# RWKV chunk stage: the masked copies of all five levels made by VectorE in place of GpSimd

## What was changed

VectorE makes the masked copies, in two operations per parity: the copy of the first level (128x256), then those of the other four levels in one operation (128x1024). They stand behind the masking of both parities and ahead of the copy of the preceding tile's results. GpSimd keeps the decayed keys only. TensorE waits for the count that fits the new order.

```diff
+                def mask_levels(i, par):
+
+                    dve.wait_ge(s.nt_masked, i * 2 + par + 1)
+                    for first, n in ((0, 1), (1, 4)):
+                        dve.tensor_tensor(nl[:, first:first + n, par, :, :], spread(nt[:, i % 2, par, 0, :, :], 1, n),
+                                          spread(g.cst[:, O_LM + 64 * (first + 1):O_LM + 64 * (first + 1 + n)].rearrange(
+                                              "p (l n) -> p l n", l=n), 2, 4), ALU.mult).then_inc(s.levels, 1)
+
...
                 for i in range(NT):
                     mask_nt(i, 0)
                     mask_nt(i, 1)
+                    mask_levels(i, 0)
+                    mask_levels(i, 1)
                     if i:
                         keep_tag(i - 1)
                     mask_t1_lb(i, 0)
...
                 hats(0)
-                for i in range(NT):
-                    for lv in range(5):
-                        for par in range(2):
-                            if lv == 0:
-                                pool.wait_ge(s.nt_masked, i * 2 + par + 1)
-                            pool.tensor_tensor(nl[:, lv, par, :, :], nt[:, i % 2, par, 0, :, :],
-                                               spread(lm[lv + 1], 1, 4), ALU.mult).then_inc(s.levels, 1)
-                    if i < NT - 1:
-                        hats(i + 1)
+                for i in range(1, NT):
+                    hats(i)
                 pool.wait_ge(s.hats, 4 * NT)
...
                 def make_y(i, lv, par):
-                    pe.wait_ge(s.levels, i * 10 + lv * 2 + par + 1)
+                    pe.wait_ge(s.levels, i * 4 + 2 * par + 1 + (lv > 0))
```

## What the kernel has to compute

```python
def wkv_scan(r, w, k, v, a, b):
    """RWKV-7 state recurrence S_t = S_{t-1}(diag(w_t) + a_t^T b_t) + v_t^T k_t, y_t = S_t r_t."""
    ...
    def step(S, inp):
        r_t, w_t, k_t, v_t, a_t, b_t = inp
        sa = jnp.einsum('bhij,bhj->bhi', S, a_t)
        S = S * w_t[:, :, None, :] + sa[..., None] * b_t[:, :, None, :] + v_t[..., None] * k_t[:, :, None, :]
        return S, jnp.einsum('bhij,bhj->bhi', S, r_t)
```

## The kernel as it stood

| | before |
|---|---|
| time, median of 3 | 2898.67 us (2890.38 to 2901.87) |
| profiled execution, its own time | 2898.76 us |
| its span | 2897.2 us |
| mean granted TensorE clock | 0.921 of full speed |
| PE busy | 2464.5 us (85%) |
| DVE (VectorE) busy | 1888.6 us (65%) |
| ACT (ScalarE) busy | 1345.3 us (46%) |
| POOL (GpSimd) busy | 403.9 us (14%) |

### Its profile

The page is one execution under the profiler, slowest core; times in us unless marked ns, Lnnn a source line. Parts: engine busy times, 40 slices in busy tenths (PEclk is TensorE's granted clock), DMA queues, the critical chain, the costliest instruction groups (busy, mean ns, idle before and its releaser), DMA issues. The chain is left out here.

```text
span 2897.2 us, 55527 instructions
## 1 busy us (share of the span) xinstructions
PE 2464.5 (85%) x23190; PEld 1894.8 (65%) x23190; DVE 1888.6 (65%) x2302; ACT 1345.3 (46%) x1545; POOL 403.9 (14%) x360
## 2 busy tenths in 40 slices
PE   3998878797687999999948997878957699999993
PEld 1998665586455777777618995647846377777772
DVE  1342664664657999999834326655655698999994
ACT  2112554332236767777622115533313477777773
POOL 0111000343001111111001110004410111111100
PEclk8999996899788999999969999979978799999996
DMA  7210003101347999999952200050015799999993
GB/s 284 68 52 26 1 1 114 68 4 67 147 176 292 383 383 379 380 380 385 338 206 88 66 24 4 1 180 4 4 65 197 280 377 384 384 383 379 382 370 126
DMA packets 129948, 567.40 MB, mean 196 GB/s; under 512 B 12168, under 2 KB 35464, under 8 KB 80272
## 3 DMA queue, kind: packets, MB, share of 16 engines
q1 hardware_dynamic: 122560, 539.05, 48.8%
q0 software_dynamic: 7168, 25.17, 3.7%
HBM read 534.72 MB, written 32.60 MB: 196 GB/s over the span
## 5 line engine op out<-in xcount | busy, mean ns | idle before, releaser
L2284 ACT ACTIVATE ff_w_hi<-ff_w_raw 128x2048 fp32r<-128x2048 f32 x376 | 719.9, 1917 | 310.6 <-PE ex_gp L2208 128.5
L2331 DVE TENSOR_TENSOR ff_w_lo<-ff_w_raw,ff_w_hi 128x2048 fp32r<-128x2048 f32 x376 | 835.4, 2284 | 15.3 <-ACT ff_w_hi L2284 15.3
L2353 POOL DMA_INDIRECT summed<-xs,ex_sent x32 | 89.5, 2798 | 920.6 <-issue 685.8
L2202 PE MATMUL ex_up<-ff_w_hi,ex_xe_hi 128*96 128x512 f32 x512 | 203.0, 397 | 5.9 <-ACT ff_w_hi L2284 5.9
L2202 PE MATMUL ex_gp<-ff_w_hi,ex_xe_hi 128*96 128x512 f32 x512 | 205.2, 401 | 3.3 <-DVE ex_xe_lo L2386 3.3
L2202 PE MATMUL ex_yp<-ff_w_hi,ex_hidT_hi 128*96 128x512 f32 x512 | 204.0, 399 | 3.7 <-DVE ex_hidT_lo L2386 3.7
L2203 PE MATMUL ex_yp<-ff_w_hi,ex_hidT_lo 128*96 128x512 f32 x512 | 203.9, 398 | 0.0
L2203 PE MATMUL ex_gp<-ff_w_hi,ex_xe_lo 128*96 128x512 f32 x512 | 203.5, 397 | 0.0
L2203 PE MATMUL ex_up<-ff_w_hi,ex_xe_lo 128*96 128x512 f32 x512 | 201.8, 394 | 0.0
L673 PE MATMUL pj_ps<-pj_w_hi,pj_hT_hi 128*128 128x256 f32 (+1 forms) x576 | 163.8, 284 | 3.4 <-DVE pj_w_lo L598 3.4
L673 PE MATMUL pj_ps<-pj_w_hi,pj_hT_lo 128*128 128x256 f32 (+1 forms) x576 | 162.8, 283 | 0.0
(11 more groups left out here) (358 smaller groups left out, 5291.8 us busy)
## 6 DMA issues: line engine op xcount, KB each, us to landing
ff_w_raw<-w_e_gate SPq DMA_DIRECT2D x128, 1024.0 KB, 6.6
ff_w_raw<-w_e_up SPq DMA_DIRECT2D x128, 1024.0 KB, 10.0
ff_w_raw<-w_e_down SPq DMA_DIRECT2D x128, 1024.0 KB, 8.1
pj_w<-w_in SPq DMA_DIRECT2D x20, 1024.0 KB, 5.4
rk_pmh<-w_mod SPq DMA_DIRECT2D x8, 2048.0 KB
mod_w<-w_mod SPq DMA_DIRECT2D x4, 2048.0 KB, 15.9
rg_mod_w<-w_mod SPq DMA_DIRECT2D x4, 2048.0 KB
mo_w<-w_out SPq DMA_DIRECT2D x2, 4096.0 KB, 15.3
```

The source lines that it names most:

```text
L2202: pe.matmul(out[:, half, :], hi(2 * q + i), w_hi[:, i, cols], start=(q == 0 and i == 0), stop=False)
L2284: act.activation(f.w_hi[:, n % HI_SLOTS, :, :], f.w_raw[:, n % RAW_SLOTS, :, :], ACT.Copy).then_inc(s.hi, 1)
L2331: eng.tensor_tensor(f.w_lo[:, n % HI_SLOTS, :, :], f.w_raw[:, n % RAW_SLOTS, :, :], f.w_hi[:, n % HI_SLOTS, :, :].bitcast(F32), ALU.subtra ...
L2353: pool.indirect_dma_start(g.summed[:, :], bass.IndirectOffsetOnAxis(sent[:, u:u + 1], 0), ye[:, u, :], None, compute_op=ALU.add).then_inc( ...
```

## Expected

A chain passing between TensorE, ScalarE and VectorE was taken to bound the chunk stage. 10 x 2.4 + 2 x 2.1 = 28 us more, less 1 to 2 us for shorter VectorE operations, gave 2925 us, range 2913 to 2937.

## On the chip

Change in run time: +0.82%.

| | before | changed |
|---|---|---|
| time, median of 5 | 2896.11 us (2890.38 to 2901.87) | 2919.85 us (2913.07 to 2924.72) |
| ratio, 95% interval | | 1.0082 (1.0068 to 1.0097), so 19.7 to 28.1 us more |
| span of the profiled execution | 2897.2 us | 2915.6 us |
| DVE busy | 1888.6 us | 1920.1 us |
| POOL busy | 403.9 us | 310.4 us |

The kernel is slower by 23.7 us, 0.8%. The forecast was 2925 us with a range of 2913 to 2937. The profiled executions took 2898.76 us before and 2917.31 us after.

The account below looks back on a forecast made before the run.

Parts of the forecast that it names:

- That GpSimd was off the path: Chunk stage: GpSimd's masked copies are ready before their levels come, so taking 7.8 us off GpSimd shortens nothing by itself.
- The length of the operations: VectorE's masked copies: 1.2 us for 1024 elements, estimated from 0.42 at 256 and 2.28 at 2048; four take about 2.95 us.
- The delay per later tile: Ten later tiles: the matmuls waiting for the preceding tile's result copy start 2.4 us later, and nothing later gives it back.
- The first tiles: First tile of each layer: no result copy, 0.43 us of idle time absorbs part, leaving about 2.1 us each.
- The gain from a silent GpSimd: VectorE's operations beside a busy GpSimd may get slightly shorter: 1 to 2 us off the sum.

## Afterwards

### Why the forecast was right, and what it left out

The forecast held: 2925 us with a range of 2913 to 2937 against 2919.85 us measured. The main cause of the 23.7 us (19.7 to 28.1) is the place of the four operations on VectorE. They take 2.94 us and stand ahead of the copy of the preceding tile's results, for which TensorE is ready and waits. With the same four operations moved into gaps in which VectorE idled anyway, the kernel took 2897.95 us, against 2897.46 before (ratio 1.0000, 0.9986 to 1.0014), with VectorE just as busy. With only the result copy swapped ahead of them it took 2904.37 us (0.17 to 0.44% above before).

Point by point:

- **That GpSimd was off the path** held in the ten later tiles. The forecast read it from the masked copies being done before the matmuls that use them. With GpSimd's copies left out in all tiles but the first of each layer, and no work added elsewhere, the kernel took 2896.40 us (ratio 0.9992 to 1.0021). In the first tile of a layer GpSimd cost time by slowing VectorE: the adding of ones took 1.03 and 1.23 us there in place of 0.68. With the copies moved into VectorE's gaps, the first step of that tile came 0.9 and 1.0 us earlier than before.
- **The length of the operations**, estimated at 1.2 us for 128x1024 by a line through 256 and 2048 elements, was 1.22 us, and the four together delayed the result copy by 2.94 us (2.95 forecast).
- **The delay per later tile** was forecast at 2.4 us, because in the kernel before TensorE was still busy with other matmuls for some 0.5 us after that copy had ended. It was 2.43 us at the matmuls of the results and 2.45 at the first level, in tiles without a clock drop. This was the step that carried the sum.
- **The first tiles**, which have no result copy, were forecast at 2.1 us each, as 0.43 us of idle time would absorb part of the four operations. But 2.95 less 0.43 is 2.5, and the masking of the second product did come 2.44 us later. The first level then came 2.08 us later and the first step 1.53, because the two additions of ones had got shorter by 0.35 and 0.55 us with GpSimd silent; behind that step some 0.5 us were lost again, and the tiles grew by 2.0 and 2.1 us. So the 2.1 came out partly for a reason that stood in another term of the sum, and that is luck.
- **The gain from a silent GpSimd** was forecast at 1 to 2 us, on top of that. It is there in one operation: the adding of ones, with two inputs from SBUF, took 834 ns on average beside GpSimd's copies and 684 after. Over 24 of them that is 3.6 us, of which 0.9 us fall on the path of each first tile, already contained in the 2.0 and 2.1 us above; in the later tiles no run shows a gain. The Trainium skill, page "SBUF — State Buffer", section "SBUF: two separate sides", says that a VectorE operation with two SBUF inputs and a GpSimd operation that reads SBUF exclude each other for the length of an operation. The trace agrees in direction: VectorE lost 0.05 to 0.55 us an operation, and one copy of GpSimd takes 0.73 us (median).
- **The clock** was left out, and this is the term that the sum lacked. The new idle time of 2.3 us on TensorE was followed by a fall of the granted clock from 2.4 to 1.2 GHz in three of ten later tiles, which cost 4.0 us together. With the four copies made twice, TensorE idled 5.5 us, the clock fell in ten tiles of ten, each drop cost 1.3 to 1.6 us, and the kernel took 2974.42 us: 77 us above before for 12 x 6.1 = 73 us of operations, of which TensorE would have hidden some. The Trainium skill, page "TensorE: Matmul & The Clock Gate", section "Why this matters for your kernels", advises against long idle gaps between bursts of matmuls, as the clock falls back to half. The trace agrees in all ten tiles with the gap of 5.5 us, and in three of ten with that of 2.3 us.

The sum of what the trace shows is 10 x 2.45 + 2 x 2.05 + 4.0 = 32.6 us, and the stage itself took 30.0 us longer (340.9 against 310.9 us). Of the 2.6 us between them, 0.8 are shorter standstills of TensorE that have no releaser in the trace: they come in the same four tiles in both kernels, 2.9 us together before and 2.1 after. The rest is not traced.

The measured 23.7 us is 6 us below the 30.0 of the stage. The 23.7 compares medians of five executions, the 30.0 a single execution of each kernel. In that pair the spans differ by 18.4 us only, so outside the stage the changed kernel was 11.6 us faster, 8.9 of them ahead of the stage's first tile (reached at 533.8 against 542.7 us), where no changed instruction has run yet. From 400 us to that point the granted clock averaged 0.83 in the changed kernel's execution and 0.77 in the one before. The changed kernel's five executions also go with the clock: the fastest, 2913.07 us, had 0.925 on average, the slowest, 2924.72 us, 0.917. So part of the 11.6 us belongs to the two executions that were profiled: the one before lies 2.7 us above its median, the changed one 2.5 below. The other 6 us stay open; the upper end of the interval, 28.1 us, comes within 2 us of the stage's 30.0. The other four kernels reached the stage at 539.6 to 542.9 us, and for them the change of the stage and of the median agree within 3.3 us: -1.3 and +0.5 us with the copies in the idle slots, +2.2 and -1.1 with GpSimd's copies left out, +7.4 and +6.9 with the result copy first, +74.2 and +77.0 with the copies made twice. The forecast's 26 to 27 us came nearer to the total than a sum with the clock in it would have. That closeness is luck too; what the runs confirm is the delay of 2.4 us per later tile.

Two expectations went wrong. With the four copies made twice, I expected 2956 to 2961 us, or about 2950, and measured 2974.42: the clock drops in all ten later tiles, some 15 us, were not in either. With the result copy moved ahead of the four operations, I expected 18 us and measured 7 (5 to 13). I had counted from the best tile of before, in which the first step starts 8.07 us after the masking. The ten later tiles average 8.42, since TensorE stands still in four of them for nothing that the profile names, and the delay of the first level fell partly into time in which TensorE had waited anyway. The cost per tile at the first step was 0.82 us and not 1.4, and some 0.4 us of it were given back later in the tile. What is late by less than an engine's own slack is not paid in full.

### What to carry to other kernels

Taking work off an engine that nothing waits for was worth nothing here, and giving it to another costs by its place in that engine's order, not by its length: the same 2.9 us a tile cost 24 us in one place, 7 behind the next operation, and nothing measurable in the gaps ahead of waits. So look for the operation of the receiving engine that another engine waits for next, and put the new work behind it, where the row after shows idle time of that length. When a change makes TensorE idle for microseconds where it had not, read the granted clock of the stretch behind the gap, too: the matmuls there may run at half speed.

### What the runs showed of the hardware

An idle gap of TensorE of 2.3 us was followed by the half clock in three of ten cases and a gap of 5.5 us in ten of ten; a drop cost 1.0 to 1.6 us in a stretch of small matmuls that takes 2.0 us at the full clock. A VectorE addition with both inputs in SBUF ran 684 ns (median) with GpSimd silent and 729 to 1233 ns beside GpSimd's multiplications. TensorE stood still 0.3 to 1.1 us ahead of the same matmul with no releaser in the trace, in the second and the fifth tile of each layer, in the kernel before, the changed one, the one with the copies in the idle slots and the one without GpSimd's later copies. In the kernels with the result copy first and with the copies made twice there was no such standstill at this matmul.
